# Dropping eight dummy matmuls, moving one small load to another queue, and moving transposes into the product before them

**Trace summary.** One profiled execution on the slowest core, in us unless ns is written; L12 is line 12 of the kernel. 1 busy time (PEld: TensorE's weight loads), 2 busy tenths in 40 slices (PEclk: granted clock), 3 DMA queues, 4 the chain that ended last, 5 costly groups with the idle time before them and its releaser, 6 DMA issues.

```text
span 294.9 us, 4892 instructions; the slowest of 8 cores (293.5 to 295.8 us)
## 1 busy us (share of the span) xinstructions
PE 173.5 (59%) x1981; PEld 111.7 (38%) x1981; DVE 172.4 (58%) x479; ACT 59.1 (20%) x159; POOL 92.1 (31%) x92
## 2 busy tenths in 40 slices
PE   8999999999802595556243736434313542345683
PEld 8786548684401343224121414212101321123472
DVE  3780101833297647976655887766598855555453
ACT  2341102740330321611000221141112100000020
POOL 3000301300067315134445106624412854428000
PEclk9999999999975569955655575865555555555757
DMA  6999999999789999999999999999999999999960
GB/s 156 333 347 327 323 374 313 341 338 334 241 261 293 319 331 344 339 332 337 344 334 341 339 337 343 313 346 334 332 330 343 340 330 344 332 346 340 317 229 18
DMA packets 12893, 93.04 MB, mean 315 GB/s; under 512 B 1604, under 2 KB 1860, under 8 KB 3784
## 3 DMA queue, kind: packets, MB, share of 16 engines
q0 software_dynamic: 9520, 67.11, 67.5%
q1 hardware_dynamic: 3272, 25.56, 26.3%
q10 hardware_dynamic: 80, 0.07, 0.1%
HBM read 92.47 MB, written 0.26 MB: 314 GB/s over the span
## 4 chain that ended last, share of the span: by engine, by line
DMA 39%; PE 27%; DVE 17%; issue 8%; POOL 5%; ACT 2%; SPq 1%; ACTq 0%; DVEq 0%; POOLq 0%
DMA w_place<-in_experts,expert 36%; PE psum L469 6%; PE psum L476 6%; POOL w_place L1301 5%; DVE o_place L1176 5%; PE psum L712 3%; DMA w_place<-in_w_in 3%; PE psum L613 3%; PE psum L523 2%; DVE diag L1186 1%; ACT active L879 1%; PE psum L766 1%; PE psum L673 1%; DVE top_i L1127 1%; DVE o_place L1106 1%
## 5 line engine op out<-in xcount | busy, mean ns | idle before, releaser
L712 PE MATMUL psum<-w_place,diag 128*32 128x128 f32 x1024 | 63.7, 395 | 112.8 <-DVE diag L1186 99.4
L1301 POOL DMA_INDIRECT w_place<-in_experts,expert x67 | 83.2, 1241 | 135.3 <-PE psum L712 98.5
L712 PEld LDWEIGHTS psum<-w_place,diag 128*32 128x32 f32 x1024 | 36.0, 150 | 139.0 <-DVE diag L1186 122.0
L1176 DVE SCALAR_TENSOR_TENSOR o_place<-w_place,o_place 128x1024 f32<-128x1024 f32 x32 | 39.2, 1224 | 24.8 <-DMA w_place<-in_experts,expert 24.8
L1176 DVE SCALAR_TENSOR_TENSOR o_place<-w_place,x 128x1024 f32<-128x1024 f32 x32 | 39.2, 1224 | 15.3 <-DMA w_place<-in_experts,expert 15.1
L879 ACT ACTIVATE active<-hidden 128x1 f32<-128x1 f32 x64 | 13.0, 203 | 140.5 <-DVE o_place L1176 140.4
L1186 DVE TENSOR_SCALAR diag<-same_token,active,gate 128x32 f32<-128x32 f32 x64 | 25.7, 402 | 20.5 <-ACT active L879 20.4
L469 PE MATMUL psum<-w_place,x_place 128*128 128x256 f32 (+1 forms) x80 | 20.2, 406 | 0.8 <-ACT x_place L805 0.7
L476 PE MATMUL psum<-x_place,w_place 128*128 128x128 f32 (+2 forms) x80 | 18.0, 382 | 0.0
L469 PEld LDWEIGHTS psum<-w_place,x_place 128*128 128x128 f32 x80 | 14.8, 190 | 5.5 <-issue 1.5
L476 PEld LDWEIGHTS psum<-x_place,w_place 128*128 128x128 f32 x80 | 11.4, 191 | 5.9 <-issue 3.9
(11 more groups left out here) (174 smaller groups left out, 190.8 us busy)
## 6 DMA issues: line engine op xcount, KB each, us to landing
q_place<-in_wq SPq DMA_DIRECT2D x4, 2048.0 KB, 18.7
o_place<-in_w_out SPq DMA_DIRECT2D x1, 4096.0 KB, 42.8
w_place<-in_w_in SPq DMA_DIRECT2D x1, 3072.0 KB, 21.4
w_place<-in_w_in SPq DMA_DIRECT2D x2, 1536.0 KB, 29.6
q_place<-in_x_rolled SPq DMA_DIRECT2D x3, 512.0 KB, 9.6
w_place<-in_experts,expert POOLq DMA_INDIRECT x67, 19.7
w_place<-in_w_in SPq DMA_DIRECT2D x2, 512.0 KB, 7.3
w_place<-in_w_in SPq DMA_DIRECT2D x1, 1024.0 KB, 11.8
```

Of the source, the lines that this page charges most:

```text
L712: last = nc.tensor.matmul(y_of[2 * s // STEPS][rows(r), i, :], diag[:, s % DIAGS, :], ring[:, s % RING, at:at + HALF_WIDE], start=False, s ...
L1176: nc.vector.scalar_tensor_tensor(out=products[:, s % 2, :], in0=ring[:, s % RING, 0:D], scalar=1.0, in1=x1_of[2 * s // STEPS], op0=ALU.mul ...
L1301: return nc.gpsimd.indirect_dma_start(out=out, out_offset=None, in_=experts, element_offset=first, in_offset=bass.IndirectOffsetOnAxis(ap= ...
```

**Old kernel.**

| what | value |
|---|---|
| median of 3 runs | 299.46 us (298.04 to 300.98) |
| the profiled execution's own time | 297.89 us |
| its span, slowest core | 294.9 us (293.5 to 295.8 over the cores) |
| TensorE matmul busy | 173.5 us, 59% |
| VectorE busy | 172.4 us, 58% |
| ScalarE, GpSimd busy | 59.1 us, 92.1 us |
| HBM read | 92.47 MB, 314 GB/s over the span |
| share of the chain that ended last | DMA 39%, PE 27%, DVE 17% |
| 48 passes of 128 columns at line 476, from 44.6 us | 5.52 us |
| one issue of a small load on SyncE's queue | 0.43 us |

**Reference program.**

```python
def reference(x, ...):
    x = layer_norm(x, ln_in_g, ln_in_b)
    for l in range(DEPTH):                      # DEPTH = 1
        mix = hybrid_mixer(x, ...)              # h = x @ w_in, split into nine column groups:
                                                # pooling, chunked attention B (q, k, v), sliding-window
                                                # attention C, spatial gating; concatenated @ w_out
        x = layer_norm(ALPHA * x + mix, ln1_g[l], ln1_b[l])
        ffn = peer_ffn(x, ...)                  # product keys, 128 experts per token gathered from 16384
        x = layer_norm(ALPHA * x + ffn, ln2_g[l], ln2_b[l])
    return x
```

**Change tried.** Three edits. The eight dummy matmuls behind the wait for tile 0's load are dropped, with the wait; the thirteen ahead of it stay. The load of the table `early` is issued from ScalarE's queue, behind ScalarE's first activation, and no longer third in SyncE's queue. The transposes of tiles 1 and 2 stand ahead of the last two of the eight chunks of the V product of the tile before, and no longer behind that product; the order of the PSUM banks follows.

```diff
--- before.py
+++ after.py
@@ -97,8 +97,10 @@
         jobs.append((("xT", tb, 0), "act_x"))
         jobs.append((("xT", tb, 1), "dve_x"))
 
+    xT(0)
     for tb in range(TB - 1):
-        xT(tb)
+        if tb + 1 < TB - 1:
+            xT(tb + 1)
         jobs.append((("V", tb), "act"))
     xT(TB - 1)
     jobs.extend([(("K", 0), "act"), (("QU",), "dve"), (("K", 1), "act"), (("QT",), "dve"),
@@ -122,7 +124,6 @@
 
 
 WARM_MATMULS, WARM_COLUMNS = 13, 128
-WARM_IN_STATS = 8
 WARM_STEPS, WARM_PER_STEP = 6, 3
 WARM_LAST_WAIT = 5
 
@@ -390,7 +391,6 @@
 
             load(x_in[:, 0, 0:512], x_rolled[0:P, 0:512], x_left_loaded)
             load(x_in[:, 0, 512:D], x_rolled[0:P, 512:D], x_loaded[0])
-            load(early[:, :], early_in, early_loaded)
             load_vb(0, vb_left_loaded)
             load_x(1)
             load_vb(1, w_loaded["VB"])
@@ -455,7 +455,7 @@
             def x_chunk_ready(tb, c):
                 pe.wait_ge((act_x_chunk, dve_x_chunk)[c // X_CHUNKS], X_CHUNKS * tb + c % X_CHUNKS + 1)
 
-            def by_token(name, weights, tb, width):
+            def by_token(name, weights, tb, width, next_tile=None):
 
                 ps = open_job(name)
                 if weights == "VB":
@@ -465,6 +465,8 @@
                 for c in range(DC):
                     if weights == "VB" and c == X_CHUNKS:
                         pe.wait_ge(w_loaded["VB"], 16)
+                    if c == DC - 2 and next_tile is not None:
+                        transposed_x(next_tile)
                     x_chunk_ready(tb, c)
                     last = nc.tensor.matmul(ps[:, 0:width], xT[:, c, tb * P:(tb + 1) * P], w_view(weights)[:, c, :],
                                             start=(c == 0), stop=(c == DC - 1))
@@ -483,12 +485,10 @@
 
             pe.wait_ge(zeros_set, 1)
             warm(WARM_MATMULS)
-            pe.wait_ge(x_loaded[0], 16)
-            warm(WARM_IN_STATS)
             pe.wait_ge(ident_set, 1)
+            transposed_x(0)
             for tb in range(TB - 1):
-                transposed_x(tb)
-                by_token(("V", tb), "VB", tb, GROUP)
+                by_token(("V", tb), "VB", tb, GROUP, tb + 1 if tb + 1 < TB - 1 else None)
 
             def first_keys_b():
                 ps = open_job(("K", 0))
@@ -813,6 +813,7 @@
             act.wait_ge(eps_set, 1)
 
             nc.scalar.activation(std[:, LN_2, 0:1], eps[:, :], ACT.Sqrt)
+            act.dma_start(early[:, :], early_in).then_inc(early_loaded, 16)
             ln_std(LN_IN)
             act.wait_ge(early_loaded, 16)
             for tb in range(TB - 1):
```

**Outcome.** New time over old: 0.989, so faster.

| | before | after |
|---|---|---|
| first comparison, medians (4 runs each) | 298.90 us (298.04 to 300.98) | 295.61 us (295.46 to 296.71), ratio 0.989, interval 0.9857 to 0.9922 |
| repeated comparison, medians (19 and 10 runs) | 298.31 us | 296.20 us, ratio 0.9942, interval 0.9911 to 0.9973 |
| span, mean of the eight cores, repeated runs | 294.28 us | 292.70 us |
| tile 0's transposes start | 8.18 us | 7.08 us |
| fifth chunk of tile 0's V starts | 12.16 us | 11.70 us |

The last five rows are means of the eight cores in the first pair of traces. One of the 19 repeated runs of before, at 308.09 us, was in a slower state of one die and is left out of the ratio, which isn't the quotient of the two medians; by the ratio the gain is 1.7 us. The change is faster, by less than 2%.

A forecast was written before the change was run, and what follows sets the result against it. The prediction took VectorE's and ScalarE's 4.0 us between tile 0's and tile 1's transposes as the bound. A 1.2 us gain, less perhaps 0.7 for a slow clock, was called likeliest 1 us: 298.5 us, range 295.8 to 301.2.

The forecast's parts named there:

- carried the front's gain unchanged from the key product to the gathers: Key product to first gather at 84.28 us: waits show no transfer, so the 1.2 us gain should reach the gathers.
- 1.2 us at the key product: End of the start stretch: V of tile 2 ends near 22.3 us instead of 23.5, 1.2 us gained.
- 0.7 for a slow clock: First transposes and V: fewer dummies and a 0.7 us gap slow TensorE, costing perhaps 0.7 us of the gain.
- Tile 0's transposes were to start 2.0 us earlier: Start of kernel: with 16 of 42 dummy passes dropped, transposes start at 6.6 us instead of near 8.6.
- VectorE's and ScalarE's work between tile 0's and tile 1's transposes as the limit: From 9.66 to 13.64 us: 4.0 us of work no step shortens; tile 1's transposes can start at 11.7 to 11.9.
- The table's move gives nothing by itself: Load queue at the start: moving the table takes one 0.43 us issue from ahead of the weights, gaining nothing alone.
- The strongest counter-case: Tiles 0 and 1: TensorE at half speed doubles 9 us, time about 303 us; slower by over 1% given 0.10.
- The forecast's one to one: From the gathers on: their stream sets the rest, so the gain reaching them should carry to the end.

The follow-up runs named there:

- two variants: Changed kernel with eight dummies and their wait put back, ratio 0.9979; changed kernel with eight tiny matmuls added in V's wait, ratio 0.998; both against the kernel before.
- the second pair of traces: Kernel before and changed kernel traced again, unedited, on one full-clock chip: key product 23.59 and 22.40 us, ratio 0.9942.
- the kernel with wider dummies: Kernel before with the same dummy columns in 26 passes in place of 42, against the kernel before: ratio 0.9975.

**Why the forecast fell short.**

The forecast was a gain of 1.0 us, to 298.5 us, in a range from 295.8 us. Measured were 295.61 us, and on repetition a median 2.1 us below that of before (296.20 against 298.31; 1.7 us by the ratio of 0.9942), with mean spans 1.6 us shorter. Two things make up that gain: the start up to the key product, which the forecast had, is 1.1 to 1.2 us shorter, and a pause of TensorE 45 us later, which it didn't have, is gone and gives 0.84 to 0.91 us.

**The main cause of the miss: a pause of TensorE in the output projection vanished.** The step that failed is the one that carried the front's gain unchanged from the key product to the gathers, because the chain of waits shows no transfer between. But the chain showed, at 69.5 us, 0.89 us of "issue" between two passes of one loop. TensorE was waiting for instructions there. A 16 KB packet on the instruction queue goes out at 67.0 to 68.3 us, takes about 1 us among the data packets, and on 13 of 16 cores (two traces) TensorE resumes 1.2 to 1.6 us after it has landed. The pause stands ahead of the 462nd pass of the program (the 463rd in two variants), whatever work that is. Sixteen dummy passes fewer put work there that comes sixteen passes later in the program; in the kernel after that work starts 1.6 to 2.6 us after the packet has landed, and so meets no wait. The stretch around the pause, from the transposes of the attention probabilities to the swap of the statistics, takes 9.28 us before (9.35 in a second trace) and 8.44 after (in both). That is 0.84 to 0.91 us of the first gather's 1.83 to 1.97 us; the front gives the rest, and about 0.1 us of the two is lost between.

Two kernels separate the count of passes from the front, on a second chip whose clock was reduced for half of this stage or more. With the same dummy columns in 16 passes fewer, and the front as late as before, the pause was gone. With eight tiny matmuls (16 passes) added to the changed kernel where TensorE waits anyway, it came back. On four cores whose clock was full again the stretch took 8.96 us in the first and 9.32 us in the second. The times of these kernels, 304.05 and 303.95 us, don't show the difference, so what the pause is worth in the whole is read from the traces at full clock and not measured alone.

The Trainium skill says the same of the path, in "Runtime: NRT & Kernel Launch", section "Instruction fetch mechanics": instructions arrive in blocks of 16 KiB, fetched by the sequencer's own queue. The trace's 16 KB packets agree. It calls the cost of a boundary mostly hidden; here it was up to 1.5 us between two passes, and the measurement decides.

**The front's gain had the forecast size, for another reason.** The forecast had 1.2 us at the key product, less 0.7 for a slow clock, and called 1 us the likeliest sum, though its terms give 0.5. Measured were 1.08 us, and 1.19 in the second pair of traces, so the 1.2 came true and the 0.7 didn't. That is in part luck: 0.4 us of it came from the table's move, which the forecast had put at nothing, and the steps were wrong. Tile 0's transposes were to start 2.0 us earlier; they start 1.10 us earlier (8.18 to 7.08, means of eight cores; 0.95 in the second pair), as the forecast took both of its times from one core, on which the dummies ended latest of all. It then took VectorE's and ScalarE's work between tile 0's and tile 1's transposes as the limit, and put tile 1's at 11.9 us. They start at 12.85 (before: 14.01). What holds V first is a load, the right half of its weights: the fifth chunk waits for it 0.6 to 1.8 us after the change. It did so by 0.4 to 1.3 us on six of eight cores before, too, but on the slowest core, whose rows were read, that wait was missing. VectorE's work on tile 1 is a limit close behind: on three of eight cores in each trace of the changed kernel the transposes of tile 1 waited another 0.15 to 0.34 us for it, and on five of eight VectorE itself had waited for tile 1 of x, 0.3 to 1.05 us. With the dummies dropped and nothing else, the transposes started earlier and the key product didn't (23.73 us, on a chip where the kernel with wider dummies had 23.60).

**"The table's move gives nothing by itself" was wrong.** Its load stood ahead of the weights, and the weights bound the front. One issue of 0.43 us less ahead of them brings the fifth chunk 0.48 us forward (12.02 with the table put back, 11.54 with it moved). Leaving out one core whose clock fell, the key product moves by 0.43 us, from 22.80 to 22.38. The other 0.8 us of the front come from the earlier transposes together with the dropped dummies. On the second chip the four cores at full clock had the key product at 22.85 us with the table and the transposes moved and all dummies in, and at 22.71 us with the eight dummies dropped and the tiny matmuls in V's wait. Single cores lie 1 us apart, so how much each of the two gives alone stays open.

**The slow clock was overrated.** Both traces of the changed kernel show the full clock on all cores from 7.2 us on, to 80 us. The strongest counter-case was TensorE at half speed through most of the work on tiles 0 and 1, with a time of 303 us. Such a fall does occur, in 3 of 40 core traces without the second batch of dummies and in none of the 32 with all dummy columns: the clock fell to half (1.2 of 2.4 GHz) for about 3.4 us, and one key product came 2.0 us late (24.81 against 22.80 us). That is a rare price and no mean shift. The 303 us don't follow from the counter-case's own 9 us, which doubled would put the time near 307 us.

**After the gathers a little is given back.** The gather that the forecast called the first, at 84.28 us, is the second of its core; the first starts at 81.53 us there, and at 81.17 us on the mean. It comes 1.83 and 1.97 us earlier in the two pairs of traces, the mean span ends 1.28 and 1.69 us earlier, and 1.58 us over all repeated runs. The forecast's one to one was nearly right.

**The size of the first measurement.** The forecast counted from 299.46 us, the median of three runs. With a fourth run it is 298.90 us, and 19 later runs on a chip with as full a clock gave 298.31. So of the 2.9 us between 298.5 and 295.61, up to 1.15 us can be the starting value, and 0.84 to 0.91 us are the pause. The first comparison's own 3.3 us are not explained by a mechanism. The two gains sum to 1.9 to 2.1 us, and the larger comparison gives 2.1 us by medians and 1.7 us by its ratio, whose interval (0.9911 to 0.9973) excludes the first one's 0.989, though the two intervals overlap. With four runs of before between 298.04 and 300.98 us, scatter is the likely rest, but that is argued.

**What to carry to other kernels.**

A gap with the releaser "issue" in the middle of a loop without a wait may be a cost and not noise: look for an instruction packet just ahead of it, and count matmuls up to it. Here an edit of eight matmuls 60 us upstream removed it or brought it back. Before putting a size on an engine's earlier start, read the same stretch on all cores; the slowest core may be the one that lacks the wait that binds the others. When loads bind a start, even an issue of 0.4 us ahead of them is on the path. And a forecast that starts from the median of three runs, 3 us apart, carries their scatter.

**What the runs showed of the hardware.**

- A 16 KB instruction packet took 0.9 to 1.4 us at 67 to 68 us of the kernel before, while data kept the DMA engines full, and TensorE resumed 1.2 to 1.6 us after it landed.
- One chip granted the full clock from 7.2 us at the latest to 80 us, while another granted 0.81, with gaps, from 18 to 27 us on, in all four kernels traced there, variants of the two compared here; the kernel before, not traced there, took 304.88 against 298.31 us. The Trainium skill, "TensorE: Matmul & The Clock Gate", section "Seeing it yourself", tells of a peak-current limit at 13/16 once three cores of a die run dense matmuls; the 0.81 agrees with it, and the first chip, where eight cores ran the same matmuls, doesn't show it in this stretch.
- Without the second batch of dummies, TensorE's clock, once it had risen, stayed full until 17 us in 37 of 40 core traces; in 3 it fell to 0.5 for 3.4 us. TensorE's idle time ahead of the first transposes, from none to 2.1 us over the 40, doesn't tell the three apart: it was 2.0 us, 2.1 us and none.
